# Gated unit with 512-column matmuls over both halves of the activations, and bank halves added by GpSimd

## The diff under test

In the up product of a step the upper and lower parts of the activations, which lie behind each other, pass in one matmul of 512 columns against the upper weights; the lower weights still meet the upper activations in a matmul of 256 columns, which adds to the left half of the bank. Gate and value have a bank each. For each bank ScalarE copies both halves to SBUF and GpSimd adds them; the taps and the product read the sums from SBUF. The rest of the stage keeps its order.

```diff
+            def halves_added(name, s, dst):                        # GpSimd
+                for f in range(2):
+                    u = GU[name] + 2 * s + f
+                    gemm_gone(pool, u)
+                    pool.tensor_tensor(dst[:, f, :], both_t[:, f, 0, :], both_t[:, f, 1, :], ALU.add).then_inc(up_summed, 1)
...
-            roots(14, len(ROOTS))
+            roots(14, 16)
+            for s in range(KF2):
+                halves_added("glu", s, up_t[:, s % 2])
+            roots(16, len(ROOTS))
...
+            def wide_products(u, w, n, ks=range(KD)):              # TensorE
+                bank = gbank(u + n)
+                for k in ks:
+                    w_hi, w_lo = (p[:, k, n * P:(n + 1) * P] for p in w)
+                    both, hi = acts[:, 0, :, k * T:(k + 1) * T], acts[:, 0, 0, k * T:(k + 1) * T]
+                    if k < KD - 1:
+                        pe.matmul(bank[:, :], w_hi, both, start=k == 0, stop=False)
+                        pe.matmul(bank[:, 0:T], w_lo, hi, start=False, stop=False)
+                    else:
+                        pe.matmul(bank[:, 0:T], w_lo, hi, start=False, stop=False)
+                        pe.matmul(bank[:, :], w_hi, both, start=False, stop=True).then_inc(gemm_ready, 1)
+
+            def wide_unit(c, u, i=None):
+                w = slot(c, KD, 256)
+                for n in range(2):
+                    gemm_start(u + n, i, 2)
+                    wide_products(u, w, n)
...
             def up(s, i=None):
                 weights_in(GC["glu"] + s, i, 4)
                 if i is None and s == 0:
-                    first_up(GC["glu"], GU["glu"], "m2", 2, 1)
+                    first_up_wide(GC["glu"], GU["glu"], "m2", 2, 1)
                     return
-                cols_unit(GC["glu"] + s, GU["glu"] + s, (0, 1), (0, 0), i)
+                wide_unit(GC["glu"] + s, GU["glu"] + 2 * s, i)
...
+            def halves_out(name, s, f, i=None):                    # ScalarE
+                u = GU[name] + 2 * s + f
+                gemm_out(act, u, i, 8)
+                copy(both_t[:, f], gbank(u)[:, :].rearrange("p (a b) -> p a b", a=2)).then_inc(gemm_free[u % 4], 1)
...
             def glu(s, i=None):                                    # ScalarE
...
-                released(act, GC["glu"] + s, i, 4)
-                act.activation(gact[:, b, :], gbank(u)[:, 0:T], ACT.Identity, scale=w, bias=bb).then_inc(glu_mid, 1)
+                halves_out("glu", s, 0, i)
+                act.wait_ge(up_summed, 8 * k + (2 * s + 1 + SUM0["glu"]))
+                act.activation(gact[:, b, :], up_t[:, b, 0, :], ACT.Identity, scale=w, bias=bb).then_inc(glu_mid, 1)
+                halves_out("glu", s, 1, i)
                 if s + 2 < KF2:
                     split_hi(GC["glu"] + s + 2, i, 4)
...
-                act.wait_ge(gemm_free[u % 4], u // 4 + 1 + k)
+                act.wait_ge(glu_prod, 4 * k + (s + 1))
                 copy(acts[:, 1, 0, T * (s % 4):T * (s % 4) + T], prod_t[:, b, :]).then_inc(hidden_hi, 1)
...
             def glu(s, i=None):                                    # VectorE
...
-                    src = gbank(u)[:, 0:T - 1] if tap == 0 else gbank(u)[:, 1:T]
+                    src = up_t[:, b, 0, 0:T - 1] if tap == 0 else up_t[:, b, 0, 1:T]
...
                 v.wait_ge(glu_act, 4 * k + (s + 1))
-                v.tensor_tensor(prod_t[:, b, :], gbank(u)[:, T:2 * T], gact[:, b, :], ALU.mult)\
-                    .then_inc(gemm_free[u % 4], 1)
+                v.wait_ge(up_summed, 8 * k + (2 * s + 2 + SUM0["glu"]))
+                v.tensor_tensor(prod_t[:, b, :], up_t[:, b, 1, :], gact[:, b, :], ALU.mult).then_inc(glu_prod, 1)
```

More of the change, by code:

```diff
@@ L70 @@
          ("v", 2, 4, 2), ("xs", 2, 4, 1), ("bc", 2, 4, 1), ("q", 2, 2, 2), ("k", 2, 6, 1), ("z", 2, 2, 2),
-         ("out", 4, 4, 2), ("glu", 22, 22, 1)]
+         ("out", 4, 4, 2), ("glu", 22, 44, 1)]
 def alternate(steps):
@@ L165 @@
 HID0 = dict(mlp0=0, mlp1=16, glu=32)
+SUM0 = dict(glu=0)
 RAW = ("h0", "m0", "h1", "m1")
@@ L319, in program @@
         square_t = view(arena, 1024, 2, 512)
+        both_t = view(arena, 9216, 2, 2, T)
         ctx = view(work, 0, 2, D)
@@ L345, in program @@
         prod_t = view(arena, 2048, 2, T)
+        up_t = view(arena, 2560, 2, 2, T)
         final = arena[:, 8192:8192 + D]
@@ L417, in program @@
         silu_c, squared = sem("silu_c"), sem("relu_squared")
+        up_summed = sem("up_halves_added")
         ada_in = [sem(f"ada_in{i}") for i in range(2)]
@@ L432, in program @@
         w_mat, y_used, nqk_ready = sem("mask_matrix_ready"), sem("mask_matrix_used"), sem("nqk_rotated")
-        glu_mid, glu_act = sem("glu_centre"), sem("glu_activated")
+        glu_mid, glu_act, glu_prod = sem("glu_centre"), sem("glu_activated"), sem("glu_product")
         out_ready, stored = sem("out_ready"), sem("stored")
@@ L440, in sbank, with gemm_out @@
             return ps[4 + u % 4]
-        def gemm_out(eng, u, i=None):
-            eng.wait_ge(gemm_ready, u + 1 if i is None else 4 * i + (u + 1))
+        def gemm_out(eng, u, i=None, per=4):
+            eng.wait_ge(gemm_ready, u + 1 if i is None else per * i + (u + 1))
         def gemm_gone(eng, u):
@@ L715, in small_start, with gemm_start @@
                     pe.wait_ge(small_free[u % 4], u // 4)
-            def gemm_start(u, i=None):
+            def gemm_start(u, i=None, rounds=1):
                 if u >= 4:
-                    pe.wait_ge(gemm_free[u % 4], u // 4 if i is None else i + u // 4)
+                    pe.wait_ge(gemm_free[u % 4], u // 4 if i is None else rounds * i + u // 4)
             def weights_in(c, i=None, pitch=0):
@@ L808, in cols_unit, with first_up_wide @@
                 ins.then_inc(gemm_ready, 1)
+            def wide_products(u, w, n, ks=range(KD)):
[14 more added lines that the diff above has]
+                    wide_products(u, w, n)
+            def first_up_wide(c, u, name, tiles=4, units=2):
+                w = slot(c, KD, 256)
+                for n in range(2):
+                    gemm_start(u + n)
+                for k0 in range(0, KD, tiles):
+                    pe.wait_ge(act_lo, LO[name] - 4 + units * (k0 // tiles + 1))
+                    for n in range(2):
+                        wide_products(u, w, n, range(k0, k0 + tiles))
             def first_up(c, u, name, tiles=4, units=2):
@@ L1938, in glu @@
             def glu(s, i=None):
-                u, b, k = GU["glu"] + s, s % 2, 0 if i is None else i
+                b, k = s % 2, 0 if i is None else i
                 w = cols[:, bass.ds(12 * k + (CA["fconv_w"] + 3 * s + 1), 1)]
                 bb = cols[:, bass.ds(4 * k + (CA["fconv_b"] + s), 1)]
-                released(act, GC["glu"] + s, i, 4)
-                act.activation(gact[:, b, :], gbank(u)[:, 0:T], ACT.Identity, scale=w, bias=bb).then_inc(glu_mid, 1)
+                halves_out("glu", s, 0, i)
+                act.wait_ge(up_summed, 8 * k + (2 * s + 1 + SUM0["glu"]))
+                act.activation(gact[:, b, :], up_t[:, b, 0, :], ACT.Identity, scale=w, bias=bb).then_inc(glu_mid, 1)
+                halves_out("glu", s, 1, i)
                 if s + 2 < KF2:
```

## What the kernel has to compute

```python
def conv_glu(h, w_up, conv_w, conv_b, w_down):      # h 256 x 1024, w_up 1024 x 5632, w_down 2816 x 1024
    gate, val = jnp.split(h @ w_up, 2, axis=-1)
    gate = depthwise_conv(gate, conv_w, conv_b)     # 3 taps along the tokens
    return (jax.nn.silu(gate) * val) @ w_down
```

## Baseline

| | |
|---|---|
| time, median of 3 runs | 1002.38 us (1001.0 to 1002.65) |
| profiled execution: its time, its span | 1002.42 us, 1000.6 us |
| busy over the span: TensorE, VectorE, ScalarE, GpSimd | 96%, 68%, 52%, 5% |
| stretch 850 to 900 us (gated unit), busy of 50 us: TensorE, VectorE, ScalarE, GpSimd | 50.00, 37.47, 23.66, 0.00 us |
| granted TensorE clock in that stretch | 1.00 |

### One profiled run, no edit

One profiled execution on the slowest core, in us unless ns is written; L12 is line 12 of the kernel. 1 busy time (PEld: TensorE's weight loads), 2 busy tenths in 40 slices (PEclk: granted clock), 3 DMA queues, 4 the chain that ended last, 5 costly groups with the idle time before them and its releaser, 6 DMA issues. The chain is left out here.

```text
span 1000.6 us, 14873 instructions
## 1 busy us (share of the span) xinstructions
PE 965.4 (96%) x5844; PEld 828.2 (83%) x5844; DVE 682.0 (68%) x948; ACT 518.0 (52%) x715; POOL 53.3 (5%) x71
## 2 busy tenths in 40 slices
PE   7989999999999999999999999999988989999997
PEld 5468889988978877899999887889866789999996
DVE  2676658999755666647788665467565687777775
ACT  2565665445446665554545554454566454444443
POOL 0310000000001110000001000000011000000000
PEclk9999999999999999999999999999997999999999
DMA  9132666767655732677988562232210535555541
GB/s 355 75 127 84 228 236 226 276 228 275 249 204 195 236 126 93 218 283 287 336 301 328 176 252 76 94 126 85 84 43 10 199 124 222 184 182 179 182 169 43
DMA packets 29520, 185.06 MB, mean 185 GB/s; under 512 B 3616, under 2 KB 4320, under 8 KB 10016
## 3 DMA queue, kind: packets, MB, share of 16 engines
q1 hardware_dynamic: 24192, 155.54, 42.8%
q0 software_dynamic: 4416, 28.31, 7.7%
q10 hardware_dynamic: 864, 0.55, 0.2%
HBM read 181.77 MB, written 2.62 MB: 184 GB/s over the span
## 5 line engine op out<-in xcount | busy, mean ns | idle before, releaser
L2027 DVE TENSOR_TENSOR split<-raw,split 128x2048 fp32r<-128x2048 f32 x122 | 279.6, 2292 | 178.5 <-ACT split L1467 177.0
L1467 ACT ACTIVATE split<-raw 128x2048 fp32r<-128x2048 f32 x121 | 231.5, 1913 | 233.5 <-PE bank L732 219.9
L730 PE MATMUL bank<-acts,split 128*128 128x256 f32 (+1 forms) x960 | 278.1, 290 | 2.7 <-DVE acts L2067 1.4
L731 PE MATMUL bank<-acts,split 128*128 128x256 f32 (+1 forms) x960 | 276.7, 288 | 0.0
L732 PE MATMUL bank<-acts,split 128*128 128x256 f32 (+1 forms) x960 | 276.7, 288 | 0.0
L730 PE MATMUL bank<-split,acts 128*128 128x512 f32 (+1 forms) x544 | 211.6, 389 | 2.7 <-DVE acts L2709 1.3
L731 PE MATMUL bank<-split,acts 128*128 128x512 f32 (+1 forms) x544 | 208.7, 384 | 0.0
L732 PE MATMUL bank<-split,acts 128*128 128x512 f32 (+1 forms) x544 | 208.6, 383 | 0.0
L730 PEld LDWEIGHTS bank<-acts,split 128*128 128x128 f32 x960 | 183.7, 191 | 9.9 <-DVE split L2027 3.3
L731 PEld LDWEIGHTS bank<-acts,split 128*128 128x128 f32 x960 | 183.8, 191 | 3.5
L732 PEld LDWEIGHTS bank<-acts,split 128*128 128x128 f32 x960 | 183.8, 191 | 1.9
(11 more groups left out here) (251 smaller groups left out, 1022.8 us busy)
## 6 DMA issues: line engine op xcount, KB each, us to landing
raw<-w_mlp SPq DMA_DIRECT2D x64, 1024.0 KB, 4.8
raw<-w_glu SPq DMA_DIRECT2D x22, 1024.0 KB, 4.8
bias<-w_ada POOLq DMA_DIRECT2D x14, 1024.0 KB, 6.8
raw<-w_qkv SPq DMA_DIRECT2D x12, 1024.0 KB, 5.5
arena<-w_glu_down SPq DMA_DIRECT2D x22, 512.0 KB, 3.3
work<-w_ada POOLq DMA_DIRECT2D x10, 1024.0 KB, 6.2
raw<-w_mla_o SPq DMA_DIRECT2D x4, 1024.0 KB, 5.1
raw<-w_moba_o SPq DMA_DIRECT2D x4, 1024.0 KB, 4.7
```

The lines of the kernel that those rows point to most:

```text
L730: pe.matmul(out_, a[0], b[0], start=first, stop=False)
L731: pe.matmul(out_, a[0], b[1], start=False, stop=False)
L1467: return act.activation(out_, in_, ACT.Copy)
L2027: v.tensor_tensor(split[:, c % 2, 1, 0:n], raw[:, c % 2, 0:n], split[:, c % 2, 0, 0:n].bitcast(F32), ALU.subtract).then_inc(lo_ready, 1)
```

## Measured

Run time went up by 1.6%.

The changed kernel takes 1018.66 us (median of 4 runs, 1015.51 to 1019.02) beside 1002.32 us of the kernel before: a ratio of 1.0159, 95% interval 1.0136 to 1.0181, or 16.3 us more between the medians.

The account below looks back on a forecast made before the run. The prediction took TensorE as the limit before, with ScalarE's loop as long after the change. A delay of 0.35 us a step, 7 us over 19 full steps, plus 1 us at the tail led to 1010 us, between 998 and 1030.

Parts of the forecast that it names:

- The wide matmuls win 0.18 us a step, 4 us in all: TensorE, gated unit: same columns in 32 matmuls instead of 48, winning about 0.18 us a step, 4 us over 22 steps.
- With the added work ScalarE's loop is as long as TensorE's even undisturbed: ScalarE before the weight split: 2.4 us of copies, tap and add must fit a gap with 2.1 us idle.
- The gate add meets VectorE's subtraction and starts only when that ends: GpSimd's gate add, ready near 890.4 us, waits for VectorE's 1.23 us subtraction, starts at 891.1 and ends at 891.85 us.
- If VectorE's next operation holds the add too, a step grows by 1.4 us and the kernel takes 1029 us: Slower case: VectorE's operation up to 892.26 us also blocks GpSimd's add; about 1.4 us a step, 1029 us; no separate chance.
- A late second copy costs 0.35 us over 19 full steps, 7 us, and 1 us more at the tail: ScalarE's second copy ends at 892.8 us, 0.35 us later than before: 7 us over 19 full steps, 1 us at the tail.

## Review

### Why the direction was right and the size too small

The change makes the kernel 16.3 us slower because ScalarE, in every step, stands still until GpSimd has added the two halves of the gate bank, and that add is held up by VectorE. Without the adds the kernel takes 1001.96 us (ratio to before 0.9999). With the adds in place, but VectorE's two neighbouring operations turned into reductions of equal length with one SBUF input, it takes 1007.22 us instead of 1018.66. So about 11 of the 16 us are the hold, shown by a run that keeps VectorE as busy. In the gated unit, which takes 15.7 us more, the hold is 11.2: 7.1 in thirteen steady steps (8.99 us a step fall to 8.44), about 4 in the first seven.

The rest, about 5 us, is ScalarE's wait for an undisturbed add, and it costs time only at the start. The first seven steps take 61.4 us with undisturbed adds, 56.9 without adds and 56.0 in the kernel before; the thirteen steady steps take 109.7, 108.7 and 110.3 us. In a steady step ScalarE had 2.1 us of idle time to spend, in the first steps, which ScalarE and VectorE pace, only 0.52 us.

Point by point:

- *The wide matmuls win 0.18 us a step, 4 us in all.* The size was high and the gain does not reach the end. A pair of 512 and 256 columns takes 0.352 us where three of 256 took 0.359, an up product 5.63 instead of 5.75 us, so 0.12 a step. Without the adds the step is 8.36 us against 8.48 and the stage 1.1 us shorter, and the time is the same as before within its interval; with the adds, cutting the matmuls back to 256 columns left the step at 8.99 us and the stage at 214.0 against 213.8 us.
- *With the added work ScalarE's loop is as long as TensorE's even undisturbed.* Right for the steady steps, nearly: with the reductions beside it and the add at 0.74 us the step is 8.44 us, against 8.36 without adds. But this is no more than the 8.48 us of the kernel before, so by itself it costs nothing there.
- *The gate add meets VectorE's subtraction and starts only when that ends.* Right in mechanism and nearly in size. The add takes 1.29 instead of 0.73 us, slips in between VectorE's two operations, and lengthens the second of them from 1.22 to 1.76 us. It ends 1.81 us after the subtraction began; the forecast had 1.96. The Trainium skill, "SBUF — State Buffer", section "SBUF: two separate sides", says that a VectorE operation with two SBUF inputs and a GpSimd operation that reads SBUF exclude each other for a whole instruction. The trace agrees to about 0.15 us: the add ended 0.58 us after the subtraction, and alone it takes 0.73. The run with reductions, which have one input, agrees too: beside them the add took 0.74 us.
- *If VectorE's next operation holds the add too, a step grows by 1.4 us and the kernel takes 1029 us.* That did not happen here. (By the forecast's own times the growth would be 1.5 us: 1.16 us from 891.1 to 892.26 on top of 0.35.) It is what happened when the two operations were turned into ones with one SBUF input and a constant, in non-contiguous order: the add took 2.2 us, the step 9.95 us, the kernel 1035.57 us. The Trainium skill, "SBUF — State Buffer", section "SBUF: two separate sides", counts a two-port fast mode among what holds the pair. Whether these ran in such a mode, no run here shows.
- *A late second copy costs 0.35 us over 19 full steps, 7 us, and 1 us more at the tail.* This is the step that failed. It treats every step as a steady one and puts the start at nothing extra, but the first seven steps lose 9.4 us, more than the thirteen steady ones with 6.5. There ScalarE had only 0.52 us of idle time instead of 2.1, so even an undisturbed add lengthens a step from 6.00 to 7.33 us. The first and the third gate add take 1.71 and 1.63 us beside VectorE on top, and the fourth weight split comes 6 us late (at 830.69 us after, 824.48 before). TensorE has no lead yet and waits 4.49 us at once; then its granted clock is 0.50, and its next 12 matmuls take 2.4 us more. A steady step costs 0.50 us more, not 0.35: from the end of the add to the start of the second copy 0.69 to 0.78 us pass, where 0.45 was put, and the step before that the forecast started from, 8.56 us between its splits, was longer than the mean of 8.48. The tail costs nothing. The forecast of 1010 us, 7.7 us slower, is less than half of the 16.3 measured. The time lies between 998 and 1030 us because that range was wide; the sum behind it had steady steps only.

### What to carry to other kernels

When work moves to another engine, look for an engine that waits for it in program order, and add up that engine's loop; then look which engine's operations the new work runs beside at that moment, because a hold inside such a loop is paid in full in every step (here 0.55 us of hold, in the add and in the step alike). Count the first steps by themselves: idle time that takes up the new work in a steady step may be missing there, and where TensorE has no lead, the late chain becomes one long wait (4.49 us here), after which the clock fell. A gain in the form of a matmul was worth nothing while TensorE waited for another engine each step: with wide and with narrow matmuls the steady step took 8.99 us.

### What the runs showed of the hardware

- Beside two back-to-back VectorE operations with two SBUF inputs a waiting GpSimd add got in between them (1.29 us, and the second VectorE operation grew from 1.22 to 1.76). Beside two with one SBUF input and a constant, in non-contiguous order, it waited through both (2.2 us). Beside reductions of the same length, with one SBUF input and one column of output, it was not held at all (0.74 us).
- After 4.49 us without work TensorE's granted clock read 0.50 in the next full stretch of 4 us, after 3.65 us it read 0.77 there, after 2.60 us it stayed at 1.00.
- Three 256-column matmuls took 0.359 us from start to start of the next three, one of 512 and one of 256 columns 0.352, so joining two into one won 0.007 us.
